# Expert outputs brought back to their tokens by four-pass 0/1 products in SBUF, in a two-layer mixture-of-experts trunk

## The edit

The outputs of a pair no longer go to DRAM. They are scaled by their gates while they are copied out of PSUM (`y_rows`), and a 0/1 matrix, made on VectorE by comparing token numbers (`selector`, 128 slots by 512 tokens), brings them to their tokens: eight plain products of 128 stationary columns by 512 for each pair, each added by VectorE to `xs` in SBUF. These products for pair p stand in TensorE's order between the products of pair p + 1. The read back from DRAM and the sums with diagonals after the last pair are gone. The banks of PSUM have fixed roles in this stage, a weight tile now holds half the rows of two matrices (two transfers of 1 MB), all ring slots and the free areas take tiles in turn, a tile's place is given back in the middle of a group of products where its half is used up, and the loops over pairs are written out.

```diff
-XG0, XG1, HA, HB, TA, YA, TB, YB = range(8)
-TILE_SLOT = (4, 5, 2, 3, 1, 0)
+BX, BT, BHA, BHB, BY0, BY1, BC0, BC1 = range(BANKS)
+CHUNK_BANKS = (BC0, BC1, BY0, BY1, BY0, BY1, BC0, BC1)
+SLOT_ORDER = ((4, 5, 2, 3, AREA_X, 1, 0), (1, 0, AREA_KV, 4, 5, 2, 3, AREA_X))
...
+            def load_moe(l, place_, j, a, b, signal):
+                first, second = ((w1, a, 8), (w3, a, 8)), ((w1, b, 8), (w3, b, 8))
+                third = ((w2, a, 4), (w2, b, 4))
+                for n, (w, e, k) in enumerate((first, second, third)[j // 2]):
+                    sp.dma_start(place_[:, n * 2048:(n + 1) * 2048], expert_part(w, l, e, k, j % 2)).then_inc(signal, 16)
...
-            def load_outputs(l):
-                wait_stored(main[l])
-                rows_of = y_dram[l].rearrange("(t p r) n -> t p (r n)", p=P, r=4)
-                for t in range(TT):
-                    for e in range(2):
-                        cols = slice(e * D, (e + 1) * D)
-                        sp.dma_start(y_pair[t][:, cols], rows_of[t][:, cols]).then_inc(y_landed[t][e], 16)
...
+            def back_to_tokens(at_, p, ns):
+                for n in ns:
+                    h, t = n // TT, n % TT
+                    if n == 0:
+                        pe.wait_ge(at_.sel_set, at_.done + p + 1)
+                    at_.wait_drained(pe, "Y", p, h)
+                    dst = take(at_, "C", p, n)
+                    pe.matmul(dst, selector[at_.turn(p)][:, t * P:(t + 1) * P], y_rows[:, h, :], start=True, stop=True)\
+                        .then_inc(*at_.fills("C", p, n))
...
-                with pe.Fori(0, main[l].rounds) as i:
-                    for u in range(2):
-                        pair(main[l], u, i)
+                gathered_rows(at_, 0, 0)
+                gathered_rows(at_, 0, 1)
+                for p in range(PAIRS):
+                    tile_of = lambda j: main_tile(at_, p, j)
+                    hidden(at_, p, 0, tile_of)
+                    if p == 0:
+                        gate_table(l)
+                    else:
+                        back_to_tokens(at_, p - 1, range(4))
+                    hidden(at_, p, 1, tile_of)
+                    hidden_turned(at_, p, 0)
+                    if p + 1 < PAIRS:
+                        gathered_rows(at_, p + 1, 0)
+                    if p:
+                        back_to_tokens(at_, p - 1, (4, 5))
+                    if p + 1 < PAIRS:
+                        gathered_rows(at_, p + 1, 1)
+                    hidden_turned(at_, p, 1)
+                    if p:
+                        back_to_tokens(at_, p - 1, (6, 7))
+                    expert_out(at_, p, tile_of)
+                back_to_tokens(at_, PAIRS - 1, range(8))
...
-            def sums(l):
-                pe.wait_ge(diag_set, l + 1)
-                for t in range(TT):
-                    for c in range(2):
-                        dst, _ = begin("sum", l, t, c)
-                        pe.matmul(dst, diag[:, 2 * TT, :], xs[:, t, c * HALF:(c + 1) * HALF], start=True, stop=False)
-                for t in range(TT):
-                    for e in range(2):
-                        pe.wait_ge(y_landed[t][e], 16 * (l + 1))
-                        for c in range(2):
-                            n = jobs["sum", l, t, c] % BANKS
-                            mm = pe.matmul(ps[:, n, :], diag[:, 2 * t + e, :],
-                                           y_pair[t][:, e * D + c * HALF:e * D + (c + 1) * HALF], start=False, stop=(e == 1))
...
+            def keep_out(at_, p):
+                at_.wait_filled(act, "Y", p, 0)
+                act.activation(y_rows[:, 0, :], ps[:, BY0, :], ACT.Copy,
+                               scale=gate_column(at_, p)).then_inc(*at_.drains("Y", p, 0))
...
+            def select(at_, p):
+                dve.tensor_scalar(selector[at_.turn(p)][:, :], iota_t, token_of[:, bass.ds(p + at_.pair0, 1)], None,
+                                  ALU.is_equal).then_inc(at_.sel_set, 1)
...
-                    dve.tensor_copy(ysb[u][b], ps[:, sig.bank(j), :]).then_inc(sig.drained[sig.bank(j)], 1)
+            def keep_out(at_, p):
+                at_.wait_filled(dve, "Y", p, 1)
+                dve.tensor_scalar(y_rows[:, 1, :], ps[:, BY1, :], gate_column(at_, p), None, ALU.mult)\
+                   .then_inc(*at_.drains("Y", p, 1))
+
+            def add_rows(at_, p, ns, first=False):
+                for n in ns:
+                    h, t = n // TT, n % TT
+                    acc = xs[:, t, h * HALF:(h + 1) * HALF]
+                    at_.wait_filled(dve, "C", p, n)
+                    if first:
+                        add = dve.scalar_tensor_tensor(out=acc, in0=acc, scalar=ALPHA, in1=ps[:, CHUNK_BANKS[n], :],
+                                                       op0=ALU.mult, op1=ALU.add)
+                    else:
+                        add = dve.tensor_tensor(acc, acc, ps[:, CHUNK_BANKS[n], :], ALU.add)
+                    add.then_inc(*at_.drains("C", p, n))
...
-                for b, j in enumerate((YA, YB)):
-                    sig.wait_drained(pool, j, p)
-                    pool.wait_ge(sig.index_ready[u][b], sig.index0[u] + 1 + i)
-                    pool.indirect_dma_start(y_dram[l], bass.IndirectOffsetOnAxis(ap=store_index[u][b][:, 0:1], axis=0),
-                                            ysb[u][b], None, bounds_check=last_half, oob_is_err=False)\
-                        .then_inc(sig.stored[u][b], 16)
```

More of the change, by code:

```diff
@@ L87, in schedule, with job_at @@
     jobs, stream = {}, []
-    count = [0]
+    uses = [0] * BANKS
+    turn = [0]
+    def job_at(b, *name):
+        jobs[name] = (b, uses[b])
+        uses[b] += 1
     def job(*name):
-        jobs[name] = count[0]
-        count[0] += 1
-        return jobs[name]
+        job_at(turn[0] % BANKS, *name)
+        turn[0] += 1
     def tile(kind, what, l, c, *last):
-        stream.append((kind, (what, l, c), jobs.get(last)))
+        stream.append((kind, (what, l, c), last or None))
     def proj_rows(l, what):
@@ L125, in xt_jobs, with area_free, moe_tiles, moe_jobs @@
                 job("xt", site, t, g)
-    def first_pair(l, js):
+    def area_free(slot, *last):
+        stream.append(("area", slot, last))
+    def moe_tiles(l, p, js):
         for j in js:
-            tile("moe", "moe", l, j)
+            stream.append(("moe", ("moe", l, p, j), None))
+    def moe_jobs(l):
+        def x_jobs(p):
+            for r in range(2):
+                job_at(BX, "X", l, p, r)
+        def chunk_jobs(p, ns):
+            for n in ns:
+                job_at(CHUNK_BANKS[n], "C", l, p, n)
+        x_jobs(0)
+        for p in range(PAIRS):
+            job_at(BHA, "H", l, p, 0)
+            if p == 0:
+                job_at(BC0, "gate_table", l)
+            else:
+                chunk_jobs(p - 1, range(4))
+            job_at(BHB, "H", l, p, 1)
+            if p + 1 < PAIRS:
+                x_jobs(p + 1)
+            if p:
+                chunk_jobs(p - 1, range(4, 8))
+            for b in range(2):
+                job_at(BT, "T", l, p, b)
+            for h in range(2):
+                job_at(Y_BANKS[h], "Y", l, p, h)
+        chunk_jobs(PAIRS - 1, range(8))
     for l in range(DEPTH):
@@ L187, in schedule @@
             v_tile(1, 1)
-            tile("ahead", "ahead", l, 0, "route", l, TT - 1)
-            first_pair(l, (4, 5))
-        else:
[L192 to L199, removed]
-        for t in range(TT):
-            for c in range(2):
-                job("sum", l, t, c)
+            moe_tiles(l, 0, (4, 5))
+        else:
+            moe_tiles(l, 0, range(PAIR_TILES))
+        for p in range(1, PAIRS):
+            moe_tiles(l, p, range(PAIR_TILES))
+        moe_jobs(l)
+        stream.append(("rest", ("rest", l), None))
         if l + 1 < DEPTH:
@@ L228, in place_tiles @@
                 release[slot] = ("filled", last)
[L229 to L245, removed]
+        tile_slots[name] = (slot, landed[slot], free)
+    return tile_slots, splits
 def count_highs():
@@ L256, in count_highs, with __init__, wait_free, wait_filled @@
     return done
[L259 to L288, removed]
+class Moe:
+    def __init__(self, l, filled, drained, silu_done, out_kept, sel_set, gathered, done, pair0, ahead):
+        self.l, self.filled, self.drained = l, filled, drained
+        self.silu_done, self.out_kept, self.sel_set, self.gathered = silu_done, out_kept, sel_set, gathered
+        self.done, self.pair0, self.ahead = done, pair0, ahead
+    def wait_free(self, eng, what, p, o):
+        b, n = self.spot(what, p, o)
+        eng.wait_ge(self.drained[b], n + self.ahead)
+    def wait_filled(self, eng, what, p, o):
+        b, n = self.spot(what, p, o)
+        eng.wait_ge(self.filled[b], n + 1)
+    def wait_drained(self, eng, what, p, o):
+        b, n = self.spot(what, p, o)
+        eng.wait_ge(self.drained[b], n + 1 + self.ahead)
+    def fills(self, what, p, o):
+        return self.filled[self.bank_of(what, o)], 1
```

(174 more changed lines are left out.)

404 lines of the change are left out of this document (177 added, 227 removed).

## The program it belongs to

```python
xb = xpad[buf_tok].reshape(n_blocks, DISPATCH_BLOCK, D)      # rows of x, gathered by expert

def expert_block(args):
    xblk, e = args
    hid = jax.nn.silu(xblk @ w1[e]) * (xblk @ w3[e])         # w1, w3: 1024 x 512
    return hid @ w2[e]                                       # w2: 512 x 1024

yb = lax.map(expert_block, (xb, block_e)).reshape(P, D) * buf_gate[:, None]
return jnp.zeros((N + 1, D), yb.dtype).at[buf_tok].add(yb)[:N]
```

## Baseline

| | us |
|---|---|
| median of 3 runs | 1786.77 (1784.99 to 1789.95) |
| the profiled execution, span | 1787.2 |
| TensorE (PE) busy | 1532.7 (86%) |
| VectorE (DVE) busy | 510.0 (29%) |
| ScalarE (ACT) busy | 335.2 (19%) |
| hidden products, L957, busy, three forms | 441.6 + 115.9 + 56.6 |
| output products, L975, busy | 233.9 |
| first to last hidden product of the kernel | 393.3 to 1741.6 |
| HBM read / written | 501.83 MB / 23.07 MB |

### Its profile

The page is one execution under the profiler, slowest core; times in us unless marked ns, Lnnn a source line. Parts: engine busy times, 40 slices in busy tenths (PEclk is TensorE's granted clock), DMA queues, the critical chain, the costliest instruction groups (busy, mean ns, idle before and its releaser), DMA issues. The chain is left out here.

```text
span 1787.2 us, 17295 instructions
## 1 busy us (share of the span) xinstructions
PE 1532.7 (86%) x6864; PEld 888.5 (50%) x6864; DVE 510.0 (29%) x789; ACT 335.2 (19%) x496; POOL 174.4 (10%) x290
## 2 busy tenths in 40 slices
PE   7999999998887887878889998997688787787886
PEld 5879877843332332323368877866333233332332
DVE  4566435231111111111255265354311111111114
ACT  4223441011011011101131212321111011011100
POOL 3000000021011010101100000001111111010100
PEclk9999999999899999999989999997799999999998
DMA  9225311769999999999732223126599999999973
GB/s 290 97 71 188 119 47 48 294 226 421 427 428 426 428 427 425 426 425 399 279 139 95 94 95 118 47 95 258 219 427 427 427 429 427 426 424 428 419 312 146
DMA packets 75729, 506.76 MB, mean 284 GB/s; under 512 B 10862, under 2 KB 10942, under 8 KB 51104
## 3 DMA queue, kind: packets, MB, share of 16 engines
q1 hardware_dynamic: 61552, 477.12, 65.3%
q0 software_dynamic: 14128, 28.96, 4.7%
HBM read 501.83 MB, written 23.07 MB: 294 GB/s over the span
## 5 line engine op out<-in xcount | busy, mean ns | idle before, releaser
L957 PE MATMUL ps<-ring,area_b 128*64 128x512 f32 x1664 | 441.6, 653 | 121.8 <-issue 98.9
L957 PEld LDWEIGHTS ps<-ring,area_b 128*64 128x64 f32 x1664 | 152.7, 150 | 357.4 <-issue 345.8
L975 PE MATMUL ps<-ring,area_a 128*64 128x512 f32 x1024 | 233.9, 597 | 35.3 <-issue 26.3
L1590 DVE TENSOR_TENSOR area_a<-area_a,ps 64x512 f32<-64x512 f32 x64 | 67.0, 1046 | 645.2 <-ACT area_a L1191 645.2
L975 PEld LDWEIGHTS ps<-ring,area_a 128*64 128x64 f32 x1024 | 77.5, 136 | 144.0 <-issue 132.8
L1294 DVE TENSOR_TENSOR w_lo<-ring,w_hi 128x2048 fp32r<-128x2048 f32 x50 | 112.4, 2287 | 126.6 <-ACT w_hi L1082 126.5
L1191 ACT ACTIVATE area_a<-ps 64x512 f32<-64x512 f32 x64 | 37.8, 590 | 575.7 <-PE ps L957 575.7
L957 PE MATMUL ps<-area_x,area_b 128*64 128x512 f32 x256 | 115.9, 607 | 17.5 <-ACT area_b L1187 13.4
L1082 ACT ACTIVATE w_hi<-ring 128x2048 fp32r<-128x2048 f32 x50 | 93.0, 1910 | 119.8 <-PE ps L683 105.7
L683 PE MATMUL ps<-x_hi,w_hi 128*128 128x512 f32 x384 | 98.4, 400 | 2.6 <-issue 2.6
L683 PE MATMUL ps<-x_hi,w_lo 128*128 128x512 f32 x384 | 95.1, 390 | 0.0
(11 more groups left out here) (214 smaller groups left out, 1594.6 us busy)
## 6 DMA issues: line engine op xcount, KB each, us to landing
ring<-in_w_dram SPq DMA_DIRECT2D x168, 2048.0 KB, 21.3
area_x<-in_w_dram SPq DMA_DIRECT2D x16, 2048.0 KB, 17.9
area_kv<-in_w_dram SPq DMA_DIRECT2D x8, 2048.0 KB, 22.8
ring<-in_w_in_odd_dram SPq DMA_DIRECT2D x6, 2048.0 KB, 8.5
ring<-in_wk_x_dram SPq DMA_DIRECT2D x4, 2048.0 KB, 7.6
ring<-in_wv_x_dram SPq DMA_DIRECT2D x4, 2048.0 KB, 7.9
ring<-in_wq_x_dram SPq DMA_DIRECT2D x4, 2048.0 KB, 7.7
ring<-in_wo_x_dram SPq DMA_DIRECT2D x4, 2048.0 KB, 7.7
```

The lines of the kernel that those rows point to most:

```text
L957: mm = pe.matmul(dst[half * SLOTS:(half + 1) * SLOTS, :], xgt[:, k, b * SLOTS:(b + 1) * SLOTS], ws[half][:, k, :], start=(k == 0), stop=(k ...
L975: mm = pe.matmul(dst[half * SLOTS:(half + 1) * SLOTS, :], hidt[b][:, q, :], w[:, q, half * HALF:(half + 1) * HALF], start=(q == 0), stop=( ...
L1590: dve.tensor_tensor(hid[b].rearrange("s (q p) -> s p q", q=4), silu_sb[b].rearrange("s (p q) -> s p q", q=4), ps[SLOTS:P, sig.bank(j), :]. ...
```

## A guess before measuring

It took weights' transfers to bound the kernel before, 29.5 us a pair, and TensorE the changed one at 25.2 + 7.0 - 2.05 + 0.4 = 30.6 us. With 0 to 10 us lost in sum, it forecast 1795 us, 8 in 10 between 1770 and 1830.

## Timing with the edit

Run time went down by 0.75%.

The changed kernel takes 1773.16 us (median of 4 runs, 1771.23 to 1776.11) against 1786.92 us before (median of 4). The ratio is 0.9925, with a 95% interval of 0.9911 to 0.9939: it is 0.75% faster. The profiled execution has a span of 1772.3 us against 1787.2, 14.9 us less.

The account below looks back on a forecast made before the run.

Parts of the forecast that it names:

- What bounds the kernel before: Between the pairs of experts: weights' transfers bind, 12.58 MB a pair at 427 GB/s, 29.5 us; TensorE busy 23.8 of 30 us.
- The scatter's worth: DMA queues: the scattered stores leave them, which helps only if transfers still bind; no time was given for it.
- Eight products add 7.03 us to a pair: TensorE in each pair: eight full products are added, and eight such products took 7.03 us in the kernel before.
- They fill the waits of 2.05 us a pair: Between the next pair's products: the eight fill waits for ScalarE and VectorE of 0.61, 0.52 and 0.92 us.
- 0.4 us a pair for changes of operand and bank, so 30.6 us: TensorE in each pair: an estimated 0.4 us for added changes, on top of 25.2 + 7.0 - 2.05 = 30.2 us.
- 5 us lost in one layer, 0 to 5 in the other: Layer 0's pairs take 483 us against 478 before, some 5 us lost; layer 1 loses 0 to 5.
- The prediction's own way to the other side: Pairs: interleaved products hide every drain, TensorE takes 29.6 us a pair, each layer saves some 11 us; about 1768 us.
- TensorE becomes the limit: In the pairs: TensorE, at 30.6 us a pair, becomes the limit, just above the transfers; VectorE stays far below.
- The ends of the layers win 2 and 3 us: After the last output: store, read back and sums vanish, about 8 us of products and adds come; 2 and 3 us won.
- the split of weights on VectorE: After a layer's last output: a split that the read back had covered now takes time; no separate size given.

## Review

### Why the prediction was wrong

The prediction forecast 1795 us, a little slower, and the kernel became 13.8 us faster. Point by point, the steps in the order of the sum:

- **What bounds the kernel before.** The prediction said the weights' transfers, at 29.5 us a pair from 12.58 MB and 427 GB/s. The binding was right and the size was not: the 13 middle pairs of layer 0 took 31.14 us each. The 427 GB/s hold the gathers and scatters too. With the scatter alone left out of the kernel before, a pair took 30.09 us and the whole 1759.7 us instead of 1789.2. The Trainium skill, page "DMA: Bandwidth & Descriptors", section "Issuing engines are not separate DMA queues", says that transfers started by different engines run on the same 16 DMA engines and interleave; the run agrees with it, 1.05 us a pair. This error did not enter the forecast, which set the new pairs against the measured 478 us of a layer.
- **The scatter's worth.** The prediction said that the scatters' leaving helps only if transfers still bind, and gave it nothing. With TensorE as the new limit that is literally so; but the scatter was what had held the old pace above TensorE's new one.
- **Eight products add 7.03 us to a pair.** Right: the block of eight after a layer's last pair took 7.39 us. In the run with the products and adds cut to 64 of 512 columns, which took 1735.3 us, the pairs and the layers' ends were 36 us shorter.
- **They fill the waits of 2.05 us a pair.** Right, though the waits were put down to ScalarE and VectorE, and those that a row gives a releaser are ScalarE's. With the products in one block between pairs, the kernel took 1837.5 us instead of 1773.2 and a pair some 2.2 us longer, of which 1.3 are two waits for ScalarE and some 0.5 a lower clock in nine of 30 pairs.
- **0.4 us a pair for changes of operand and bank, so 30.6 us.** This is the step that failed: a term that no row showed. TensorE went from one kind of product to the next without a gap, and a pair took 30.03 us, 0.12 below the sum of the rows without the allowance (25.2 + 7.0 - 2.05 = 30.15). Over 32 pairs the 0.45 us between 30.6 and 30.15 are 14 us. The prediction's parts, 5 us lost in one layer, 0 to 5 in the other and 5 won at the ends, add up to 0 to 5 us lost (it wrote 0 to 10, and forecast 8); without the 14 us they are 9 to 14 us won, so the sign hung on this term. For a layer's pairs the rows then give 16 x 30.15 - 7 = 475 us instead of 483, and they took 476.1 and 477.9 us. The first pair of a layer is longer than that working has it: it keeps two waits, 1.3 us, and holds 2.0 us of other products (the table of gates), and in layer 1 its first 32 product records took 8.90 us at a lower clock instead of 7.09. The prediction's own way to the other side, a pair of 29.6 us with every wait hidden, had the mechanism but a pace below what the rows add up to. Its 1768 us do not follow from it: two layers at 11 us and 5 us at the ends give about 1760. That 1768 lies near the measured 1773 us is partly luck.
- **TensorE becomes the limit.** Right: with half of the weights' bytes moved, the kernel took 1774.9 us, and a pair the same 30.03 us. But it is not the limit by "just above the transfers", as the prediction had it. With the products cut to 64 columns transfers bind, and a pair takes 30.69 us: the new tiles come in twice as many packets and at 421 GB/s instead of 428. TensorE sets the pace only because the weights that lie ready at a layer's start last through its 16 pairs.
- **The ends of the layers win 2 and 3 us.** Mis-sized, by parts put at nothing: 5.6 us from the last output of layer 0 to the first product of the next layer's mixer, 7.3 us from the last output of layer 1 to the end. The part that was counted, up to the norm's first statistics, is 3.5 us (16.5 to 13.0) and 3.6 us (11.9 to 8.3). The rest is the norm, 2.0 us shorter in each layer (after layer 1, 17.2 us from its first statistics to its last operation, 19.2 before), since its statistics no longer wait for the sums' products, and 1.7 us behind the last norm, for which no cause was sought. After layer 0 the sums' first product began 4.20 us behind the last output, and no row says what it waited for. After layer 1 the trace shows the products of the sums to have bound, and hardly the read back: TensorE made its products with ALPHA for 7.1 us and went on at once to those with the gates, its loads of them held by the read back for about 1 us in all. No run took one of the two away alone; with the scatter alone left out the ends were 0.1 us longer and 1.8 us shorter. That the split of weights on VectorE would come to light was right (4.5 us, just ahead of the statistics).
- **Not foreseen:** the untouched part of layer 1 took 5.2 us more, all of it in TensorE's busy time, with its mean clock lower. With the products in one block, the same work in another order, that part took 359.9 us, near the 359.0 of the kernel before; with half of the weights' bytes it took 364.5. Why is open.

The main cause of the outcome: the pairs had been paced by transfers that the scatter slowed, at 31.14 us; they are now paced by TensorE at 30.03 us, with eight more products in each, since these run in what had been waits. That makes the pairs of the two layers 6.7 us shorter, net, where 5 to 10 us had been forecast as lost. Nearly twice as much, 12.9 us, comes from the layers' ends, where eight products and their adds stand in place of the store, the read back and the 24 products for each layer's sums; 5.2 us are lost again in between. The pairs' part is shown by runs, the ends' part is read from the traces. Had the scatter gone at no cost to TensorE, 29.5 us would have been won.

### What to carry to other kernels

Take the pace of a stage from its trace, over ten periods, and not from bytes over bandwidth: for a pair of experts in the kernel before, 31.14 us was the one and 29.5 the other, and the small scatters of another queue were most of the difference. To see how much room an engine has, add up the rows of one period (here one pair of experts), without an allowance for switching that no row shows; where two limits lie within 4% of each other, the sign of a change hangs on it. Count the whole of what ends with a stage, the norm behind it included: the ends gave 12.9 us where 5 had been counted. Work added to TensorE belongs where it waits for another engine: the same eight products spread out or in one block made some 62 us of difference.

### What the runs showed of the hardware

A DMA share of 1.01 does not mean that transfers bind. It stood there when TensorE set the pace (1.02 at 421 GB/s) and when the transfers did (1.01 at 427); at half the bytes it fell only to 0.70, with the pace unchanged.

Weights came a little more slowly in the new layout of tiles, which brings the same bytes in twice as many packets. With 860 packets of the hardware queue in 30 us, the engines moved 428 GB/s, with 1691 packets 421 GB/s, both at a share of 1.01 to 1.02. Where transfers bound, a pair took 30.09 us with the first and 30.69 us with the second. No run changed the packets alone.

The granted clock fell in a kernel whose waits are all short. With the products in one block, TensorE waited twice for 0.6 to 0.7 us in a pair of 31.7 us, and in nine of 30 pairs the clock's mean was about 0.95, part of the time at 1.2 instead of 2.4 GHz, and the output products took 8.76 instead of 7.09 us. With the products spread, and without those waits, it stayed at 1.00 in every stretch looked at between 430 and 850 us. The amount of idle time does not decide it: with the products cut to 64 columns TensorE was busy for only 25.85 of 30 us (530 to 560 us), and the clock was 1.00.

Float32 products of 128 and of 64 stationary columns and turns of 64 or 128 columns follow each other on TensorE without a gap: 30.03 us in pair after pair.
